# Expert weights in units of 4 MB instead of 2 MB, through a ring of 1 MB halves

## The diff under test

From the seventh expert on (e = 6) a load takes four halves: 4 MB, 32 KB per partition. The last expert is again loaded two halves at a time, and its w_down one half at a time. A load that would cross the end of the ring is cut in two there. In DRAM w_gu now lies in chunks of four halves and w_down in one chunk of four halves per expert, so that a partition's run for four halves is contiguous; the smaller loads read a part of such a run. TensorE's code is as before, but its waits (through `landings`) are for the larger loads.

```diff
--- before.py
+++ after.py
@@ -42,9 +42,11 @@
 ROUNDS = SEQ // CAP
 HALVES = 23
 PER = 12
-GU_K = 2
-DN_K = 4
+GU_K = 4
+DN_K = 8
 UNITS = PER // 2
+FIRST_ONES = HALVES + 5
+FIRST_FOURS = 6
 HALF = 2 * D
 ALPHA = 2 ** 0.25
 EPS = 1e-5
@@ -97,13 +99,21 @@
     return g % HALVES, g // HALVES
 
 
-def landing(e, j):
+def unit(e, j):
 
     g = PER * e + j
-    pos, use = g % HALVES, g // HALVES
-    if use == 0 or pos in (HALVES - 1, 0) and (g - j % 2) % HALVES == HALVES - 1:
-        return pos, "one", j
-    return (g - j % 2) % HALVES, "two", j - j % 2
+    if g < FIRST_ONES or e == NE - 1 and j >= KD:
+        size = 1
+    elif e < FIRST_FOURS or e == NE - 1:
+        size = 2
+    else:
+        size = 4
+    first = j - j % size
+    pos = (g - j % size) % HALVES
+    if pos + size > HALVES:
+        split = HALVES - pos
+        first, size = (first, split) if j - first < split else (first + split, size - split)
+    return first, size
 
 
 def landings():
@@ -111,8 +121,9 @@
     count, at = [0] * HALVES, {}
     for e in range(NE):
         for j in range(PER):
-            pos, how, first = landing(e, j)
-            if how == "one" or j == first:
+            first, size = unit(e, j)
+            pos = half_of(e, first)[0]
+            if j == first:
                 count[pos] += 1
             at[e, j] = pos, 16 * count[pos]
     return at
@@ -351,18 +362,15 @@
             gu_v = w_gu.rearrange("(e i) p k n -> e i p (k n)", e=NE)
             dn_v = w_down.rearrange("(e i) p k n -> e i p (k n)", e=NE)
 
-            def chunk(e, i):
-                return gu_v[e, i] if i < KD // GU_K else dn_v[e, i - KD // GU_K]
-
-            def load_half(e, j):
+            def span(e, j, n):
+                i = j % 4
+                src = gu_v[e, j // 4] if j < KD else dn_v[e, 0]
+                return src[:, i * HALF:(i + n) * HALF]
+
+            def load(e, j, n):
 
                 pos = half_of(e, j)[0]
-                src = chunk(e, j // 2)[:, j % 2 * HALF:(j % 2 + 1) * HALF]
-                sp.dma_start(room(pos), src).then_inc(half_full[pos], 16)
-
-            def load_two(e, j):
-                pos = half_of(e, j)[0]
-                sp.dma_start(room(pos, 2), chunk(e, j // 2)).then_inc(half_full[pos], 16)
+                sp.dma_start(room(pos, n), span(e, j, n)).then_inc(half_full[pos], 16)
 
             for g in range(HALVES):
                 if g == QT:
@@ -387,19 +395,16 @@
                         sp.wait_ge(wo_free, int(name[-1]) + 1)
                     else:
                         wait_step(LAST[name])
-                load_half(g // PER, g % PER)
+                load(g // PER, g % PER, 1)
 
             for e in range(HALVES // PER, NE):
                 for j in range(HALVES % PER if e == HALVES // PER else 0, PER):
-                    pos, use = half_of(e, j)
-                    how, first = landing(e, j)[1:]
-                    if how == "one":
-                        sp.wait_ge(half_free[pos], use)
-                        load_half(e, j)
-                    elif j == first:
-                        sp.wait_ge(half_free[pos], use)
-                        sp.wait_ge(half_free[pos + 1], use)
-                        load_two(e, j)
+                    first, size = unit(e, j)
+                    if j == first:
+                        for i in range(size):
+                            pos, use = half_of(e, j + i)
+                            sp.wait_ge(half_free[pos], use)
+                        load(e, j, size)
 
             sp.wait_ge(half_free[NORM2], NE * PER // HALVES)
             sp.dma_start(ln2_gain, ln2_g[0].partition_broadcast(P)).then_inc(ln2_in, 16)
@@ -412,7 +417,7 @@
                         for h in range(2):
                             for i in range(UNITS):
                                 sp.wait_ge(again_free[i], 2 * (r * (NE // 2) + m) + h + 1)
-                                sp.dma_start(room(2 * i, 2), chunk(2 * m + h, i)).then_inc(again_full[i], 16)
+                                sp.dma_start(room(2 * i, 2), span(2 * m + h, 2 * i, 2)).then_inc(again_full[i], 16)
 
             for t in range(NT):
                 for i, cut in enumerate(halves):
```

## The computation

```python
def reference(x, ...):
    h = hybrid_mixer(x, ...)
    x = layer_norm(DEEPNORM_ALPHA * x + h, ln1_g[l], ln1_b[l])
    h = topk_moe(x, w_router[l], b_router[l], w_gu[l], b_gu[l], w_down[l], b_down[l])
    return layer_norm(DEEPNORM_ALPHA * x + h, ln2_g[l], ln2_b[l])

# in topk_moe, for a block of tokens xb that chose expert e
    gu = xb @ w_gu[e] + b_gu[e]                 # w_gu[e]: 1024 x 2048
    gate = jnp.minimum(gu[:, :D_FF], SWIGLU_LIMIT)
    up = jnp.clip(gu[:, D_FF:], -SWIGLU_LIMIT, SWIGLU_LIMIT)
    act = (up + 1) * (gate * jax.nn.sigmoid(SWIGLU_ALPHA * gate))
    return act @ w_down[e] + b_down[e]          # w_down[e]: 1024 x 1024
```

## Baseline

| what | before |
|---|---|
| time, median of 3 | 1137.5 us |
| the profiled execution's own time | 1134.85 us |
| its span | 1133.1 us |
| PE busy | 1060.5 us (94%) |
| HBM read | 434.74 MB |
| mean rate over the span | 385 GB/s |

### Its profile

How to read it: one execution, slowest core, us unless ns; L and a number is a source line. 1 busy time by engine, 2 the same in 40 slices (tenths; PEclk the granted TensorE clock), 3 DMA queues, 4 the chain that set the end, 5 groups by cost and what they waited for, 6 DMA issues and landing times.

```text
span 1133.1 us, 11679 instructions
## 1 busy us (share of the span) xinstructions
PE 1060.5 (94%) x5118; PEld 555.8 (49%) x5118; DVE 236.0 (21%) x462; ACT 95.7 (8%) x161; POOL 47.4 (4%) x34
## 2 busy tenths in 40 slices
PE   8999999999999999999999999999899989998984
PEld 7888884654545454545343434343334343433322
DVE  0182113412121221212121212121111212121214
ACT  0021100200101010101010101010100010100001
POOL 3900000000000000000000000000000000000002
PEclk9999999899999999999989999999999999999997
DMA  9963867599999999999999999999999999999992
GB/s 297 413 246 115 348 236 269 187 412 428 427 427 428 428 428 426 425 430 427 425 427 428 427 427 427 428 426 428 427 427 428 426 429 427 427 426 428 429 422 83
DMA packets 37862, 436.82 MB, mean 385 GB/s; under 512 B 4625, under 2 KB 5201, under 8 KB 7633
## 3 DMA queue, kind: packets, MB, share of 16 engines
q1 hardware_dynamic: 37408, 435.81, 92.4%
q10 hardware_dynamic: 400, 0.23, 0.1%
HBM read 434.74 MB, written 1.05 MB: 385 GB/s over the span
## 4 chain that ended last, share of the span: by engine, by line
PE 56%; DMA 34%; SPq 7%; DVE 2%; issue 0%; DVEq 0%; ACT 0%
DMA arena<-in_w_gu_dram 34%; PE bank L873 19%; PE bank L652 12%; PE bank L916 10%; SPq L365 7%; PE wide L847 4%; PE bank L839 3%; PE bank L753 1%; PE bank L760 1%; PE bank L858 1%; PE bank L884 1%; PE bank L904 1%; PE bank L640 0%; PE bank L815 0%; SPq L361 0%
## 5 line engine op out<-in xcount | busy, mean ns | idle before, releaser
L873 PE MATMUL bank<-arena,feat 128*64 128x512 f32 x2048 | 467.5, 598 | 48.2 <-DMA arena<-in_w_gu_dram 47.6
L873 PEld LDWEIGHTS bank<-arena,feat 128*64 128x64 f32 x2048 | 204.0, 137 | 294.8 <-issue 148.2
L916 PE MATMUL bank<-arena,work 128*64 128x512 f32 x1024 | 227.9, 597 | 0.5
L916 PEld LDWEIGHTS bank<-arena,work 128*64 128x64 f32 x1024 | 73.1, 137 | 139.3 <-issue 124.4
L1234 DVE TENSOR_SCALAR work<-bank 128x512 f32<-128x512 f32 x32 | 22.1, 692 | 432.1 <-PE bank L873 432.1
L652 PE MATMUL bank<-feat,arena 128*128 128x256 f32 x448 | 98.3, 380 | 0.0
L652 PEld LDWEIGHTS bank<-feat,arena 128*128 128x128 f32 x448 | 84.6, 190 | 12.3 <-issue 1.1
L1266 DVE COPY feat<-bank 64x512 f32<-64x512 f32 x32 | 22.0, 689 | 237.7 <-PE bank L904 237.7
L847 PE MATMUL wide<-feat,work 128*128 128x512 f32 x136 | 62.9, 605 | 0.9 <-DVE feat L1266 0.9
L581 ACT ACTIVATE bank<-work 128x512 f32<-128x512 f32 x32 | 19.2, 601 | 483.6 <-DVE work L1234 483.6
L839 PEld LDWEIGHTS bank<-work,xs 128*128 128x128 f32 x480 | 54.7, 192 | 9.4 <-issue 9.4
(11 more groups left out here) (134 smaller groups left out, 422.2 us busy)
## 6 DMA issues: line engine op xcount, KB each, us to landing
arena<-in_w_gu_dram SPq DMA_DIRECT2D x116, 2048.0 KB, 46.0
arena<-in_w_down_dram SPq DMA_DIRECT2D x57, 2048.0 KB, 46.3
arena<-in_w_gu_dram SPq DMA_DIRECT2D x24, 1024.0 KB, 12.5
arena<-in_w_in_dram SPq DMA_DIRECT2D x14, 1024.0 KB, 22.3
arena<-in_w_down_dram SPq DMA_DIRECT2D x14, 1024.0 KB, 8.8
arena<-in_w_o_attn_dram SPq DMA_DIRECT2D x4, 1024.0 KB, 4.9
arena<-in_w_out_dram SPq DMA_DIRECT2D x4, 1024.0 KB, 4.8
arena<-in_w_o_pool_dram SPq DMA_DIRECT2D x2, 1024.0 KB, 18.8
```

The source lines that it names most:

```text
L873: mm = pe.matmul(ps[half * CAP:(half + 1) * CAP, :], xg[:, k, i, :], w[:, col:col + 512], start=(k == 0 and j == 3), stop=(last and j < 3))
L916: mm = pe.matmul(down_ps[part:part + CAP, :], actT[:, k % 4, k // 4, :], w[:, (k % 2) * D + half * 512:(k % 2) * D + (half + 1) * 512], st ...
```

## Measured

The edit saved 0.56% of the run time.

| what | before | after |
|---|---|---|
| time, median of 9 runs each | 1136.41 us | 1129.84 us |
| ratio after / before | | 0.9944, 95% interval 0.9933 to 0.9954 |
| span of the profiled execution | 1133.1 us | 1127.9 us |
| TensorE busy | 1060.5 us | 1068.1 us |

The kernel became 0.56% faster, 6.4 us by the ratio (5.2 to 7.6); the interval reaches to either side of 0.5%. The first three runs of the kernel before gave 1137.5 us; nine give 1136.41.

What follows compares the result with a forecast made beforehand. It took the weight stream, DMA engines full at 427 GB/s, to bound the kernel. From 1137.5 us, 8 us gained by longer runs less 0.5 us given back at the end gave 1130 us, range 1123 to 1138.

Steps and rivals of the forecast that it cites:

- That the stream sets the end, and TensorE has 9% to spare: From 700 us: DMA engines full at 427 GB/s, TensorE busy 182.45 of 200 us; its waits there all for w_gu.
- a fixed tail: After the last w_gu unit lands at 1099.33 us: TensorE, act, w_down and norm, taken as fixed.
- The fixed cost of a run, 11 ns: Weight stream, experts 6 to 30: a 32 KB run takes 1217 ns instead of 1228, 0.9% less.
- the 13 us that went with 22 ns: Weight stream, experts 6 to 30: gain if each run's fixed cost were the full 22 ns.
- The sum, 8 us of gain in the stream: Experts 6 to 30, 315 MB, 737 us at 427 GB/s: 8 us taken, between 6.6 and 13 us.
- 0.5 us given back by TensorE's lag at the end: Last expert: TensorE, starting units only when 4 MB are down, arrives with backlog; 2 MB units nearly let it catch up.
- The last w_down by 1 MB brings nothing: Last expert: w_down products start at 1107.22 us after the act chain, with no DMA wait, so no gain.
- The way to be slower: Near 320 us the queue runs dry, and longer waits lower TensorE's clock: 5 us lost, 1142 us; slower given 0.10.

Runs made afterwards that it cites:

- run 100: Not a run's label: the text reads "in every run 100 MB had been moved", where 100 MB is an amount moved by the weight queue.

## Review

### Why the prediction was right, and by how much

The main cause is the length of a partition's run in DRAM and SBUF. Each run costs its DMA engine a fixed 8 to 10 ns beyond its bytes, and the weight stream, which sets the end, had about half as many runs after the change. A packet is one run. A packet of 16 KB took 613 ns and one of 32 KB 1216 ns, 10 ns less than two. From 100 to 420 MB moved the stream took 750.1 us before and 745.0 us after. With the 4 MB units but runs of 16 KB it took 750.1 us (kernel 1137.5 us, beside 1135.8 us before), with the new DRAM layout alone, its loads still of 2 MB at most, 750.0 us (1136.0 us), and with runs of 8 KB 760.6 us (1145.1 us). Those 10.5 us more are twice the 5.1 us gained, for twice as many runs added as the change saved. The stream's 5.1 us over 320 MB are most of the measured gain, 6.4 us (5.2 to 7.6). No run shows where the rest comes from; the profiled executions differ by 5.2 us.

Point by point:

- **That the stream sets the end, and TensorE has 9% to spare.** Right in the main. TensorE was busy 9 us longer in 600 to 1000 us of the kernel after, and the end still moved with the landings: the last part of the w_gu of expert 30, the last but one, landed 5.4 us earlier, and the span ended 5.2 us earlier. Which landing decides was not foreseen. The forecast had the end follow the last w_gu unit of all plus a fixed tail; after the change TensorE did not wait for that unit any more, and the end followed the landing one expert earlier, at 1064.53 us, with 63.4 us of work behind it. Nor was every wait before for w_gu: two, of 2.3 and 0.9 us near the end, were for VectorE.
- **The fixed cost of a run, 11 ns, taken as half of the 22 ns that an early window of the kernel before allowed.** Right in size: 10 ns from the packets. By the stream, 32 KB on one of the 16 engines take 745.0 us x 16 engines / (320 MB / 32 KB) = 1220.6 ns after the change, and 750.1 us give 1229.0 ns before it: 8.4 ns, averaged over all loads, those cut at the ring's end among them. The 22 ns came from reading the window from 50 to 56 us, at 412 GB/s, as runs of 8 KB, but 330 of its 494 packets were smaller, 275 of them of 4 KB. With nothing but 8 KB runs the stream runs at 421 GB/s, so the 13 us that went with 22 ns were out of reach. Halving it was a guess about the small transfers, not something the window showed; the lengths of single packets in the trace would have given the 10 ns at once. The row of that window in the kernel before:

```profile
DMA packets 494, 2.47 MB, mean 412 GB/s; under 512 B 55, under 2 KB 55, under 8 KB 330
```

- **The sum, 8 us of gain in the stream.** Somewhat too large. My own 11 ns gave 6.6 us, and I moved it towards 13. The stream gave 5.1 us over 320 MB. That 1130 us meets the measured 1129.84 us is in part luck: the forecast started from 1137.5 us, where nine runs put the kernel before at 1136.4 us, and it took off 7.5 us in all, where 6.4 us were gained. The two errors of 1.1 us cancelled. Nor was the side of 0.5% settled, since the measured gain is 0.46 to 0.67%.
- **0.5 us given back by TensorE's lag at the end.** Of the right kind, but its size is not settled. With 4 MB units in runs of 16 KB the kernel was 2.5 us (0.9 to 4.0) slower than before, though its stream was as fast. In its profiled execution 1.5 us went to the low clock in the unit from which TensorE is busy to the end (8.63 us instead of 7.09 us). In the change's own profiled execution that unit ran at the full clock, and the end was as long as before (63.4 beside 63.1 us). With the last two experts in smaller units the low clock was gone from there, but the last w_gu unit landed 27.6 and 27.7 us after 420 MB had been moved, where it was 25.8 us in the kernel before, and the changed kernel did not get faster by it (ratio 0.9959 beside 0.9944, intervals overlapping). Why it landed later stays open; both of these kernels also load the last w_down by 1 MB, and no run separates that.
- **The last w_down by 1 MB brings nothing.** Its mechanism holds: with the last w_down put back to 2 MB loads there is no wait for w_down in the trace either. Its price is not settled closer than the noise: that kernel took 1132.5 us beside 1135.8 us before, and its ratio (0.9957, 0.9940 to 0.9975) can't be told from the change's 0.9944.
- **The way to be slower.** The queue did not run dry where the large units begin: 430 GB/s in 300 to 400 us. TensorE's clock did fall, to a mean of 0.97 in 600 to 1000 us, but mid-stream that was absorbed, and the stream was 5.1 us faster all the same.

The Trainium skill, page "DMA: Bandwidth & Descriptors", section "Where 436 GB/s comes from", puts the ceiling of the SBUF ports at 435.2 GB/s, and says that between HBM and SBUF the HBM side, about 358 GB/s per core, binds; it reckons that as half of a stack's 716 GB/s. The first agrees with these traces: the means over 600 to 1000 us, 421, 427 and 430 GB/s with runs of 8, 16 and 32 KB, come closer to it and stay under it. The second does not hold for this case, where the kernel ran on one core and moved 430 GB/s, nearly all of it read from HBM; here the measurement decides.

### What to carry to other kernels

When the stream of weights sets the end and the DMA engines are already full, look at the lengths of single packets before reasoning from a rate: a fixed part of 8 to 10 ns in a run of 16 KB is worth 0.7 to 0.8% when runs are doubled, doubling once more could bring about half of that (an estimate from the same 8 to 10 ns; no run has it), and larger loads without longer runs bring nothing. A larger unit also lengthens the waits of the engine that consumes it; that is free while there is slack, and has to be checked at the last units, where nothing absorbs it. A gain of half a per cent is seen more sharply by comparing the same stretch of the stream (within 0.3 us here) than by the kernel's time, which varied by several us.

### What the runs showed of the hardware that was not expected

- After an idle stretch of 2.2 to 2.9 us TensorE often came back at its lower clock (where it was read off, 0.54 and 0.58 of full speed over the next 3.4 us, then 0.95 to 1.00), and 32 products took up to 8.78 us instead of 7.09 us. It did not always: in the kernel after, 8 of the 10 waits of over 2.2 us were followed by it, those of 2.25 and 2.64 us by 7.09 us. After the usual 1.2 us waits of the kernel before it did not happen.
- This makes long and short waits alternate much of the time. The delayed unit mostly leaves a short wait behind it (0.5 to 0.7 us in the kernel after, between 700 and 900 us), after which the clock stays up, and the next wait is long again. Where the deciding unit at the end came after a long wait, its products took 1.5 to 1.7 us more (8.63 and 8.76 us).
- The closing packet of a load, 9 ns on each engine, did not show in the stream when there were half as many: 750.1 us for 320 MB both times.
- The stream runs dry once, between about 205 and 215 us, until the first expert's products free their halves. The time at which that happens differed by up to 4 us between profiled executions (210.9 to 215.0 us) and was passed on nearly unchanged: in every run 100 MB had been moved 110.8 to 111.9 us after it.
